# Routing of a hierarchical MoE done tile by tile inside the out-projection stage

### What is the reference?

```python
x = x + concat([y_a, y_b, y_c]) @ w_out                 # called x2 in the kernel
h = x2 * rsqrt(mean(x2 * x2) + EPS) * norm2_g           # xn
pg = softmax(h @ wg + bg); gw, gi = top_k(pg, 1)        # 4 groups
le = (h @ we + be).reshape(t, 4, 8)[row, gi]            # 8 experts of the group
ew, ei = top_k(softmax(le), 2); ew = ew / ew.sum()
eid = gi * 8 + ei                                       # two assignments for each token
# tokens sorted by expert into blocks of 128 rows
out = (silu(xb @ w_gate[e]) * (xb @ w_up[e])) @ w_down[e]
y = x2 + segment_sum(out * gw * ew, token)
```

### What does the change do?

The router reads x2 transposed directly; the row's scale is applied to its logits and the gain is multiplied into the router weights beforehand. Transposes, router, selection, ranks and slot products are done for each tile within the loop over the out-projection tiles, and a running table is reduced by each tile's product. The tables of overflow blocks are made inside the branch at the end. The transposed tile is copied by ScalarE in place of VectorE, except the last half.

```diff
+            col(g2c[:, :], a["norm2_g"][0], KD)
...
-                    sp_.wait_ge(wo_ps, 2 * NT)
+                    sp_.wait_ge(wo_ps, 6 * NT)
                     for j in range(4):
                         expert_half(0, j)
-                sp_.wait_ge(xn_ready, t + 1)
-                sp_.dma_start(xn_d[t * P:(t + 1) * P, :], xn[t % 2]).then_inc(xn_stored[t % 2], 16)
+                else:
+                    sp_.wait_ge(xn_ready, t + 1)
+                    sp_.dma_start(xn_d[t * P:(t + 1) * P, :], xn[t % 2]).then_inc(xn_stored[t % 2], 16)
...
-            pool.wait_ge(slot_ready, 2)
             for b in range(2):
                 pool.wait_ge(xn_stored[b], 16 * NT // 2)
+            pool.wait_ge(slot_ready, 1)
...
+            def h2T_evac(t, h):
+                act.wait_ge(xn_ps, 2 * t + h + 1)
+                nc.scalar.copy(h2T[t % 2][:, 4 * h:4 * h + 4, :],
+                               bank[6][:, :].rearrange("p (k t) -> p k t", k=4)).then_inc(h2T_ready, 1)
             for t in range(NT):
+                if t >= 1:
+                    h2T_evac(t - 1, 1)
                 if t + 2 < NT:
                     y_round(t + 2)
                 if t == 0:
                     act.wait_ge(c_in, 32)
                     nc.scalar.copy(by_run(g2p, KD), natural(g2b, KD)).then_inc(g2_ready, 1)
+                h2T_evac(t, 0)
...
-            act.wait_ge(wo_ps, 2 * NT)
-            for j in range(2):
+            act.wait_ge(wo_ps, 6 * NT)
+            hi(0, 0)
+            act.wait_ge(xn_ready, NT)
+            act.dma_start(xn_d[(NT - 1) * P:, :], xn[(NT - 1) % 2]).then_inc(xn_stored[(NT - 1) % 2], 16)
+            for j in range(1, 4):
                 hi(0, j)
             act.wait_ge(rt_arg, 1)
             nc.scalar.activation(kT[:, 328:368], kT[:, 288:328], ACT.Exp).then_inc(rt_exp, 1)
-            for j in range(2, 4):
-                hi(0, j)
             x_hi_evac(0, 0)
...
+            V.tensor_tensor(rw[:, :, :], rw[:, :, :], bc(g2c[:, :].unsqueeze(2), [P, KD, NR]),
+                            ALU.mult).then_inc(rwg_ready, 1)
...
-            def h2T_evac(t):
-                for h in range(2):
-                    dve.wait_ge(xn_ps, 2 * t + h + 1)
-                    V.tensor_copy(h2T[t % 2][:, 4 * h:4 * h + 4, :],
-                                  bank[6 + h][:, :].rearrange("p (k t) -> p k t", k=4)).then_inc(h2T_ready, 1)
...
             def logits(t):
                 dve.wait_ge(lg_ps, t + 1)
-                V.tensor_tensor(L[:, t, :], bank[6][:, 0:NR], rb[:, :], ALU.add).then_inc(lg_out, 1)
+                dve.wait_ge(x2_rs, t + 1)
+                V.scalar_tensor_tensor(L[:, t, :], bank[7][:, 0:NR], rs[:, t:t + 1], rb[:, :], ALU.mult,
+                                       ALU.add).then_inc(lg_out, 1)
+                dve.wait_ge(lg_out, t + 1)
+            def top2(t):
+                dg = place_of[1]
+                link(V.tensor_reduce(gmax[:, t:t + 1], L[:, t, 0:NG], AX, ALU.max))
+                link(V.scalar_tensor_tensor(gt, L[:, t, 0:NG], gmax[:, t:t + 1], dg, ALU.is_equal, ALU.mult))
+                link(V.tensor_reduce(gfirst, gt, AX, ALU.max))
+                link(V.tensor_scalar(gt, dg, gfirst, -1.0, ALU.is_equal, ALU.add))
+                link(V.scalar_tensor_tensor(lm.rearrange("p (g e) -> p g e", g=NG),
+                                            bc(gt.unsqueeze(2), [P, NG, EPG]), BIG,
+                                            L[:, t, NG:NR].rearrange("p (g e) -> p g e", g=NG), ALU.mult, ALU.add))
+                link(V.max(top[:, t, :], lm))
+                link(V.max_index(top_at[:, t, :], top[:, t, :], lm))
+                for k in range(TOPK):
+                    last = V.tensor_scalar(A[:, t, k, :], place_of[0], top_at[:, t, k:k + 1], None, ALU.is_equal)
+                link(last)
+                V.tensor_tensor(Mb[:, t, :], A[:, t, 0, :], A[:, t, 1, :], ALU.add).then_inc(hot_ready, 1)
+                V.tensor_tensor(blk_r[:, (t % 2) * P:(t % 2 + 1) * P].rearrange("p (k v e) -> p k v e", k=TOPK, v=2),
+                                bc(A[:, t].unsqueeze(2), [P, TOPK, 2, NE]),
+                                bc(vals[:, t].unsqueeze(3), [P, TOPK, 2, NE]), ALU.mult)
+            def rank(t):
+                dve.wait_ge(rank_ps, t + 1)
+                V.tensor_tensor(ranked, A[:, t], bc(bank[7][:, 64:64 + NE].unsqueeze(1), [P, TOPK, NE]),
+                                ALU.mult).then_inc(rank_out, 1)
+                dve.wait_ge(rank_out, t + 1)
+                link(V.tensor_reduce(rk16[:, TOPK * t:TOPK * t + 2], ranked, AX, ALU.add))
+            def slot_hot_of(t):
+                for k in range(TOPK):
+                    c = (TOPK * (t % 2) + k) * P
+                    last = V.tensor_scalar(slot_r[:, c:c + P], count, rk16[:, TOPK * t + k:TOPK * t + k + 1], None,
+                                           ALU.is_equal)
+                last.then_inc(slot_hot, 1)
+            def slot_take(t):
+                dve.wait_ge(slot_ps, t + 1)
+                V.tensor_tensor(left, left, slot_bank(t)[:, P:P + 2 * NE], ALU.subtract).then_inc(slot_out, 1)
+                dve.wait_ge(slot_out, t + 1)
...
+            def x2_part(t, h, part):
+                xc = x2[:, t, h * BANK:(h + 1) * BANK]
+                ps = bank[3 * h + part][:, :]
+                dve.wait_ge(wo_ps, 3 * (2 * t + h) + part + 1)
+                if part == 0:
+                    link(V.tensor_tensor(xc, xc, ps, ALU.add))
+                elif part == 1:
+                    link(V.scalar_tensor_tensor(xc, ps, ra[:, t:t + 1], xc, ALU.mult, ALU.add))
+                else:
+                    V.scalar_tensor_tensor(xc, ps, rc[:, t:t + 1], xc, ALU.mult, ALU.add).then_inc(x2_ready, 1)
             for t in range(NT):
                 dve.wait_ge(x_in[t], 32)
                 dve.wait_ge(yc_rs, t + 1)
-                for h in range(2):
-                    if t >= 2 and h == 1:
-                        h2T_evac(t - 2)
-                    dve.wait_ge(wo_ps, 2 * t + h + 1)
-                    xc = x2[:, t, h * BANK:(h + 1) * BANK]
-                    link(V.tensor_tensor(xc, xc, bank[3 * h][:, :], ALU.add))
-                    link(V.scalar_tensor_tensor(xc, bank[3 * h + 1][:, :], ra[:, t:t + 1], xc, ALU.mult, ALU.add))
-                    V.scalar_tensor_tensor(xc, bank[3 * h + 2][:, :], rc[:, t:t + 1], xc, ALU.mult,
-                                           ALU.add).then_inc(x2_ready, 1)
+                for part in range(3):
+                    x2_part(t, 0, part)
+                if t >= 1:
+                    logits(t - 1)
+                    if t == 1:
+                        dve.wait_ge(g2_ready, 1)
+                    top2(t - 1)
+                x2_part(t, 1, 0)
+                x2_part(t, 1, 1)
+                if t >= 2:
+                    slot_take(t - 2)
+                x2_part(t, 1, 2)
+                if t >= 1:
+                    rank(t - 1)
+                if t == NT - 1:
+                    dve.wait_ge(xn_ps, 2 * NT)
+                    V.tensor_copy(h2T[t % 2][:, 4:8, :],
+                                  bank[0][:, :].rearrange("p (k t) -> p k t", k=4)).then_inc(h2T_ready, 1)
+                if t >= 1:
+                    slot_hot_of(t - 1)
...
+            t = NT - 1
+            logits(t)
+            top2(t)
+            slot_take(t - 1)
+            rank(t)
+            slot_hot_of(t)
+            dve.wait_ge(slot_ps, NT)
+            V.tensor_tensor(idx[:, 0:NE], left[:, 0:NE], slot_bank(t)[:, P:P + NE], ALU.subtract).then_inc(slot_ready, 1)
+            V.tensor_tensor(asg[:, 0:NE], left[:, NE:], slot_bank(t)[:, P + NE:P + 2 * NE],
+                            ALU.subtract).then_inc(slot_ready, 1)
+            V.tensor_tensor(arg4, L[:, :, 0:NG], bc(gmax.unsqueeze(2), [P, NT, NG]), ALU.subtract)
+            link(V.tensor_tensor(arg[:, NT * NG:], top[:, :, 1], top[:, :, 0], ALU.subtract))
+            V.tensor_copy(e16.rearrange("p (t k) -> p t k", t=NT), top_at[:, :, 0:TOPK]).then_inc(rt_arg, 1)
+            def weights():
+                dve.wait_ge(rt_exp, 1)
+                link(V.tensor_reduce(gsum, ex[:, 0:NT * NG].rearrange("p (t g) -> p t g", g=NG), AX, ALU.add))
+                link(V.scalar_tensor_tensor(den, ex[:, NT * NG:], 1.0, gsum, ALU.add, ALU.mult))
+                link(V.reciprocal(wts[:, 0, :], den))
+                link(V.tensor_tensor(wts[:, 1, :], wts[:, 0, :], ex[:, NT * NG:], ALU.mult))
+            def overflow_count():
+                dve.wait_ge(cnt_ps, 1)
+                link(V.tensor_copy(cnt, bank[7][:, 2 * P:2 * P + NE]))
+                link(V.tensor_scalar(nbi, cnt, float(P - 1), None, ALU.add))
...
+                ov = sqs[0:1, P:P + NOVF * NE].rearrange("p (j e) -> p j e", e=NE)
+                link(V.tensor_tensor(ov, bc(oend[0:1, :].unsqueeze(1), [1, NOVF, NE]),
+                                     bc(jrow[0:1, :].unsqueeze(2), [1, NOVF, NE]), ALU.is_le))
```

(216 more changed lines are left out.)

96 lines of the change are left out of this document (24 added, 72 removed).

### What did one profiled run look like?

The page is one execution under the profiler, slowest core; times in us unless marked ns, Lnnn a source line. Parts: engine busy times, 40 slices in busy tenths (PEclk is TensorE's granted clock), DMA queues, the critical chain, the costliest instruction groups (busy, mean ns, idle before and its releaser), DMA issues.

```text
span 1131.7 us, 13546 instructions
## 1 busy us (share of the span) xinstructions
PE 1021.7 (90%) x4696; PEld 760.8 (67%) x4696; DVE 820.0 (72%) x899; ACT 628.7 (56%) x753; POOL 267.4 (24%) x257
## 2 busy tenths in 40 slices
PE   5999999999997999638999999999999999999930
PEld 3444755555555888536888888888888888888820
DVE  3143747568876544674998989899899998999835
ACT  3011733343543433214887888787888787787810
POOL 3000004224220222110332322334334233222000
PEclk8999999999998999758999999999999999999975
DMA  6702020000004000606999999999999999999938
GB/s 223 238 1 75 1 75 0 1 1 1 0 2 167 38 38 38 260 9 233 361 384 376 384 378 380 399 387 375 397 377 377 387 386 383 381 389 384 353 142 321
DMA packets 61648, 257.52 MB, mean 228 GB/s; under 512 B 19432, under 2 KB 21496, under 8 KB 37040
## 3 DMA queue, kind: packets, MB, share of 16 engines
q1 hardware_dynamic: 50064, 235.88, 54.5%
q0 software_dynamic: 9360, 17.03, 4.1%
q10 hardware_dynamic: 2192, 4.20, 1.0%
HBM read 248.97 MB, written 25.17 MB: 242 GB/s over the span
## 4 chain that ended last, share of the span: by engine, by line
PE 85%; DVE 7%; DMA 4%; ACT 2%; issue 1%; POOL 1%; SPq 0%; POOLq 0%; DVEq 0%; ACTq 0%
PE bank L1783 31%; PE bank L1793 15%; PE bank L1541 10%; PE bank L1748 8%; PE bank L1533 8%; DMA ring<-assignment_rows 3%; PE bank L1773 3%; PE bank L1805 1%; DVE uc L1080 1%; PE bank L1727 1%; DMA g<-in_norm_g_dram 1%; DVE hT L1001 1%; PE bank L1670 1%; PE bank L1693 1%; PE bank L1839 1%
## 5 line engine op out<-in xcount | busy, mean ns | idle before, releaser
L1288 DVE TENSOR_TENSOR w_lo<-ring,w_hi 128x2048 fp32r<-128x2048 f32 x192 | 436.3, 2290 | 50.9 <-ACT w_hi L895 50.1
L895 ACT CAST w_hi<-ring 128x2048 fp32r<-128x2048 f32 x192 | 367.0, 1914 | 99.0 <-DMA ring<-in_moe_w_up_dram 50.5
L1783 PE MATMUL bank<-w_hi,x_hi 128*128 128x512 f32 x512 | 210.2, 410 | 3.5 <-DVE w_lo L1288 2.1
L1783 PE MATMUL bank<-w_hi,x_lo 128*128 128x512 f32 x512 | 201.9, 394 | 0.0
L1783 PE MATMUL bank<-w_lo,x_hi 128*128 128x512 f32 x512 | 200.8, 392 | 0.0
L1541 PE MATMUL bank<-ring,hT 128*128 128x512 f32 (+1 forms) x384 | 142.8, 529 | 1.0 <-ACT zAV L719 1.0
L1541 PEld LDWEIGHTS bank<-ring,hT 128*128 128x128 f32 x384 | 71.7, 190 | 63.2 <-issue 55.8
L1783 PEld LDWEIGHTS bank<-w_hi,x_hi 128*128 128x128 f32 x512 | 97.0, 189 | 21.9 <-issue 2.5
L1783 PEld LDWEIGHTS bank<-w_hi,x_lo 128*128 128x128 f32 x512 | 96.6, 189 | 21.8
L1783 PEld LDWEIGHTS bank<-w_lo,x_hi 128*128 128x128 f32 x512 | 97.3, 190 | 17.9
L1533 PE MATMUL bank<-hT,ring 128*128 128x512 f32 x192 | 85.0, 605 | 2.5 <-DVE hT L1001 2.5
(11 more groups left out here) (307 smaller groups left out, 1428.0 us busy)
## 6 DMA issues: line engine op xcount, KB each, us to landing
ring<-in_moe_w_gate_dram SPq DMA_DIRECT2D x64, 1024.0 KB, 7.5
ring<-in_moe_w_up_dram SPq DMA_DIRECT2D x64, 1024.0 KB, 7.3
ring<-in_moe_w_down_dram SPq DMA_DIRECT2D x64, 1024.0 KB, 7.5
late<-in_x_dram SPq DMA_DIRECT2D x16, 512.0 KB, 6.9
ring<-assignment_rows SPq DMA_DIRECT2D x16, 512.0 KB, 6.0
ring<-in_w_in_dram SPq DMA_DIRECT2D x3, 2048.0 KB, 13.0
ring<-in_w_out_dram SPq DMA_DIRECT2D x2, 2048.0 KB, 8.3
xn_scratch<-zG SPq DMA_DIRECT2D x8, 512.0 KB, 2.6
```

What stands on the lines that cost most here:

```text
L895: nc.scalar.copy(w_hi[m][:, :], raw[m]).then_inc(e_hi, 1)
L1288: V.tensor_tensor(w_lo[m][:, :], raw[m], w_hi[m][:, :].bitcast(F32), ALU.subtract).then_inc(e_lo, 1)
L1783: last = M(bank[bk][:, :], l[b][:, xk], w[j][:, wk], start=(kk == 0 and n == 0), stop=(kk == KD - 1 and n == 2))
```

### How fast was the old version?

| | before |
|---|---|
| median of 3 runs | 1134.29 us |
| lowest and highest | 1132.32, 1134.38 us |
| profiled execution, its own time | 1133.47 us |
| span of the profiled execution | 1131.7 us |
| mean granted clock of TensorE | 0.951 |
| busy TensorE / VectorE / ScalarE / GpSimd | 90 / 72 / 56 / 24 % |
| share of the chain that ended last: TensorE / VectorE | 85 / 7 % |
| store of one xn tile, issue to landing (median) | 2.6 us |
| 440 to 460 us: TensorE and VectorE busy | 20.00 and 9.20 us |
| 480 to 500 us: TensorE and VectorE busy, granted clock | 7.30 and 14.21 us, 0.50 |

### What happened to the run time?

Change in run time: -0.99%.

| | before | after |
|---|---|---|
| median | 1134.29 us | 1121.83 us (5 runs) |
| lowest and highest | 1130.69, 1134.74 us | 1118.95, 1126.21 us |
| ratio, with 95% interval | | 0.9901 [0.9872, 0.9929] |
| span of the profiled execution | 1131.7 us | 1119.4 us |
| mean granted clock of TensorE | 0.951 | 0.965 |

The change is faster by 12.5 us. The page of the kernel after: busy time, share of the span and instructions, then TensorE's busy tenths in 40 slices of 28 us. The last line is TensorE's row on the page of the kernel before.

A forecast was written before the change was run, and what follows sets the result against it. The gap between out-projection and experts was to be held by the last normalised tile's store, then the gather. Saving 26.8, less 6 in the stage and 3 before expert 1, gave 18: 1116 us, range 1108 to 1123.

The forecast's parts named there:

- First product at E + 24.5: Gap before the experts: first expert product 24.5 us after the last out-projection product, where it was 51.3, saving 26.8.
- 14, 1, 6.5 and 3.4: After the last out-projection product: store lands near 14 us, gather starts in 1, takes 6.5, first expert product 3.4 later.
- Before E in all about 6: Out-projection stage: two more routers of 1.71, transposes 0.9, rank and slot products with small waits cost about 6 us.
- 3 lost: Ahead of expert 1: weights and overflow count, about 4.1 us on VectorE between x_lo piece and w_lo, lose 3 us.
- The fear of 3 us a tile: Out-projection tiles: longer VectorE and ScalarE orders make TensorE wait some 3 us each, 21 in all, about 1137; given little.

### Why was the prediction too fast by 6 us?

The prediction was 1116 us with a range up to 1123; the kernel took 1121.83 us, 12.5 less than before where 18 less was forecast. Against the kernel before on the same chip the ratio of 0.9901 is 1123.1 us of the median before, just outside the range. The direction and the main mechanism were right; the price of what the change gives back was not.

**The main cause of the gain** is that selection, ranks and slot products of seven of eight tiles now run on a VectorE that had waited for TensorE's out-projection products. The hole from the last of these products to the first expert product shrank from 51.3 to 25.8 us. With everything else of the change kept and only this chain run behind the stage, tile by tile, the hole was 49.1 us and the kernel took 1142.5 us, 1.0% more than before. So the router on x2, the copies on ScalarE and the overflow tables behind the branch do not pay by themselves: they took 2.2 us off the hole, while the stage was 9.6 us longer than before. Whether the chain could be hidden without them was not tried.

**"First product at E + 24.5"**, E the end of the last out-projection product: 25.8 measured, near, but through misses that cancel, and the prediction's own terms give 24.9 (14, 1, 6.5 and 3.4). The store of the last normalised tile was said to hold the gather, which is so: with 20 small VectorE steps (4.1 us) added ahead of the slots the time did not change. It was said to be issued at E + 9 and to land at E + 14. It was issued at E + 7.9, took 9.04 us and landed at E + 17.0. The gather, put at 6.5, took 4.4, with the loads all but over by then. With two of the six megabytes of loads ahead of the store and the rest held back until it had landed, the store took 2.6 us, and then the gather took 7.0 beside the others, so that the first product came 2.0 us earlier and no more. The loads are not the whole cause of that: with no load beside it, but the same VectorE subtraction, a gather took 5.6.

**"Before E in all about 6"** is the step that failed: what the stage of out-projection products grows by was put at about 6 us, and it grew by 10.2 in the profiled pair (103.6 to 113.8). The prediction counted 3.4 for two more router groups, 0.9 for one more set of transposes, and so 1.7 for rank products, slot products and small waits. Seven router groups of about 1.8 us stand in the stage against five of 1.71, 4.1 us, and the transposes add about 1. Rank and slot products are 1.4. The other two terms were mis-sized or left out. The first is waits: in the second tile TensorE waited 0.56 and 1.22 us for ScalarE's copies of the first transposed tile, with ScalarE's gain copy (2.08 us) ahead of the first half's copy, and square and scaling ahead of the second's. The other is the out-projection products themselves, which were put at nothing: cut into shorter runs by all that was set between them, they took about 2 us more. By tiles, the second took 15.9 us against 10.9, the third 14.16 against 11.8, and each later one 14.16 against 13.62, 0.54 more. About half of the 0.54 is rank and slot products: with them behind the stage a tile took 13.9.

**"3 lost" to weights and overflow count** was right in cause and too small in size. These steps lengthened TensorE's pause ahead of expert 1 by 2.6 us, near the 3. The stretch from the first expert product to expert 1 grew by 1.9 only, as the 24 products at its start took 7.70 us against 8.42, and 2.5 us more came because expert 1's first twelve products then ran at the lower clock, 5.46 us against 3.00. That is 4.4 together. Moved ahead into VectorE's idle stretch while the gather runs, the two stretches gave 4.2 us back, and the kernel took 1116.6 us, against 1123.0 for the changed kernel timed with it. TensorE's pause there is 7.5 us in the changed kernel, and the granted clock read 0.50 behind it, 1.2 GHz; with a pause of 4.9 us (in the kernel before, and with the count moved) it stayed at 1.00, 2.4 GHz. In all six traces with the 7.5 us pause the twelve products took 4.4 to 5.5 us, in the two with 4.9 they took 3.0. The prediction priced the wait and not the clock. The Trainium skill, "TensorE: Matmul & The Clock Gate", section "What's actually happening", says that the default state is throttled and that activity releases the throttle. This trace agrees: the clock read 0.50 behind the longer pause and 0.94 again from 518 to 522 us, when TensorE had been busy.

**The fear of 3 us a tile** of new waits did not come true: only the second tile shows waits, 1.8 us together, and from the fourth on a tile is 0.5 us longer without any.

Summed with what was measured, 25.5 - 10.2 - 4.4 is 10.9 us; the profiled pair shows 1.8 more from its first 356 us, which lie within the scatter of that stretch. A second set of runs gave 1123.0 us and a ratio of 0.9913 [0.9891, 0.9936], which is 9.8 us and fits that sum. What stays open is how much the split transposes alone cost; no run took them apart from the rest.

### What carries over to other kernels?

When a serial chain moves under a busy engine, price three things: the hole it leaves (which is then held by the next releaser, here a store that shares the DMA engines with weight loads), the work that it adds to the busy engine's own stream from the first tile on, with the first tile's waits and the longer time of a stream cut into pieces, and the places where the leftovers land. Leftover small steps belong into an idle stretch of their engine; 3.7 us of them between two links of the critical chain cost 4.4 here, 2.5 of it because TensorE ran at 1.2 GHz behind the longer pause. And put a small store that something waits for ahead of big loads, but count what the loads then do to the next transfer.

### What did the runs show of the hardware?

**A small VectorE step blocked by GpSimd.** One step on 4 columns takes 0.23 us in the second tile of the changed kernel and 2.07 in the last, where it ends with GpSimd's multiply. Timeline:

```profile
378.44 0.23 DVE L1341 TENSOR_SCALAR kT<-desc,kT 128x4 f32<-128x4 f32 x1
...
473.58 2.35 POOL L640 TENSOR_TENSOR zG<-zG,uc 128x1024 f32<-128x1024 f32 x1 [2.23 <-ACT zG L919]
...
473.69 0.16 DVE L1340 TENSOR_REDUCE kT<-kT 128x1 f32<-128x4 f32 x1
...
473.89 2.07 DVE L1341 TENSOR_SCALAR kT<-desc,kT 128x4 f32<-128x4 f32 x1
```

The reduce that began after GpSimd's multiply was not held, the scalar step was, until 475.96; the multiply ended at 475.93. That the multiply held it is read from these times, no run was made for it. The Trainium skill, "SBUF — State Buffer", section "Who interferes with whom", says that copies, casts and tensor_scalar can take a port pair that GpSimd's instruction then holds for its whole length, and that a reduce never contends; both agree here. It cost nothing in the changed kernel, as the store came later. With the store at 2.6 us the same step, again 2.07 us, lies in the chain that holds the gather.

**The gather's descriptors beside a VectorE subtraction.** GpSimd's first indirect DMA instruction took 1.31 us with VectorE idle (the changed kernel) and 2.88 us in two runs where VectorE's subtraction of two SBUF tiles had begun 0.6 us before it. It is no fixed price: the instruction took 1.68 us where the subtraction had begun 1.8 us before it (the run with the 20 small steps), and in the kernel before 1.31 with the subtraction beginning 0.56 us behind it, and the next one there 4.29. With the selection at the end no load ran beside the gather and it still took 5.58 us instead of 4.4; that it is VectorE that slows it was not tried by itself. With two megabytes of loads ahead of the store and the rest behind it, both loads and the subtraction stand beside a gather of 7.03 us. GpSimd in those two runs, selection at the end and store by itself:

```profile
507.26 2.88 POOL L649 DMA_INDIRECT hT<-xn_scratch,idx  x1 [32.49 <-DVE asg L1427]
```

```profile
483.61 2.88 POOL L653 DMA_INDIRECT hT<-xn_scratch,idx  x1 [4.69 <-DVE asg L1437]
```

**A store of 0.5 MB among queued loads** took 9.04 and 8.15 us with 6 MB of loads, 7.71 with 4 MB and 2.6 with none beside it. Two megabytes fewer helped little: the other four were issued ahead of it, and from 478 to 484 us, while it was under way, the DMA engines moved 215 to 434 GB/s.
